# Reordering VectorE and ScalarE work at the end of the input stage, and beginning six output tiles in the recurrent stage

## The diff under test

`LORA_AT` puts the two low rank products of pair 0 at steps 30 and 42 of unit 16 (before: step 48 of it, step 3 of unit 17), `KK_AT` the norm sums and their way back at steps 3 and 21 of unit 17 (before: 6 and 30), and the last S5 outputs begin at step 6 and come evenly. VectorE copies the third S5 kernel ahead of the third states, and does `gelu_out` in the middle of `s5_outs`. ScalarE forms the low ranks ahead of the shifts of keys and values, and copies tile 16 out later. Six output tiles (4, 0, 1, 2, 3, 5) are begun before `XA[:, 3]` is there, instead of four; six of their products stand in `end` of the last pair, and seven instead of four behind the squares. The group norm of the last pair moves to PSUM bank 7.

```diff
--- before.py
+++ after.py
@@ -28,7 +28,7 @@
 KEYS = 80
 EXPM05 = 0.6065306597126334
 GELU_C = 0.7978845608028654
-LORA_AT, KK_AT = ((16, 48), (17, 3)), ((17, 6), (17, 30))
+LORA_AT, KK_AT = ((16, 30), (16, 42)), ((17, 3), (17, 21))
 GELU_ROOT = 0.044715 ** 0.5
 TWO_PI_HI, TWO_PI_LO = 6.28125, 0.0019353071795864769
 ROUND = 12582912.0
@@ -372,7 +372,7 @@
             return 2 if p == 0 else 0
 
         def ln_bank(p):
-            return 4 if p == NPAIR - 1 else 6
+            return 7 if p == NPAIR - 1 else 6
 
         def active(l):
             return [g for g in range(3) if LEVELS[g] > l]
@@ -698,9 +698,9 @@
             S5_AT = {(7, 3): (s5_transposes, 0), (8, 3): (s5_ends, 0), (8, 30): (s5_kernel, 0), (10, 3): (s5_transposes, 1),
                      (10, 30): (s5_ends, 1), (11, 21): (s5_kernel, 1), (12, 3): (s5_transposes, 2), (12, 30): (s5_ends, 2),
                      (13, 12): (s5_kernel, 2), (14, 30): (s5_transposes, 3), (15, 3): (s5_ends, 3), (15, 21): (s5_kernel, 3)}
-            for j5, at in enumerate(((11, 6), (13, 15), (15, 24), (17, 9))):
+            for j5, at in enumerate(((11, 6), (13, 15), (15, 24), (17, 6))):
                 for j in range(4):
-                    S5_AT[at[0], at[1] + 3 * j + (3 if j5 == 3 and j > 1 else 0)] = (s5_y, j5, j)
+                    S5_AT[at[0], at[1] + 3 * j] = (s5_y, j5, j)
             S5_AT[LORA_AT[0]], S5_AT[LORA_AT[1]] = (wa, 0, 0), (wa, 0, 1)
             S5_AT[KK_AT[0]], S5_AT[KK_AT[1]] = (kk, 0), (kk_back, 0)
 
@@ -1047,6 +1047,32 @@
                     ln_mean(p - 1)
                 sample_end(p)
 
+            def slot_in(s):
+                pe.wait_ge(ring_in[s % RING], ring_base[s % RING] + 16 * (s // RING + 1))
+
+
+            EARLY_TILES, LAST_K = 6, NPAIR - 1
+            early = iter([(j, k) for j in (4, 0, 1, 2, 3, 5) for k in AB_ORDER if k != LAST_K])
+
+            def mixer_ready(k):
+                pe.wait_ge(*((x5_ready, k - 3) if k >= 4 else (ab_out, k + 1)))
+
+            def out_tile(j, k):
+                s = SLOT0["out"] + j // 2
+                wt = ring[s % RING].rearrange("p (k c) -> p k c", k=KT)[:, k, (j % 2) * P:(j % 2 + 1) * P]
+                if k == AB_ORDER[0] and j % 2 == 0:
+                    slot_in(s)
+                if k == AB_ORDER[0] and j == 0:
+                    pe.wait_ge(gh_ready, 2 * NPAIR)
+                mixer_ready(k)
+                return mm(PS[:, j, 0:ND], wt, XA[:, k], start=(k == AB_ORDER[0]), stop=(k == LAST_K))
+
+            def beside_end(n):
+                for _ in range(n):
+                    step = next(early, None)
+                    if step:
+                        out_tile(*step)
+
             def end(p):
 
                 nxt, prev = p + 1 < NPAIR, p > 0
@@ -1060,35 +1086,15 @@
                 else:
                     glu(0)
                 tile_gh(p, 1)
+                if not nxt:
+                    beside_end(3)
                 if prev:
                     gate(p - 1)
                 if nxt:
                     bonus(p + 1)
+                else:
+                    beside_end(3)
                 outputs_in(p)
-
-            def slot_in(s):
-                pe.wait_ge(ring_in[s % RING], ring_base[s % RING] + 16 * (s // RING + 1))
-
-
-            EARLY_TILES, LAST_K = 4, NPAIR - 1
-            early = iter([(j, k) for j in range(EARLY_TILES) for k in AB_ORDER if k != LAST_K])
-
-            def mixer_ready(k):
-                pe.wait_ge(*((x5_ready, k - 3) if k >= 4 else (ab_out, k + 1)))
-
-            def out_tile(j, k):
-                s = SLOT0["out"] + j // 2
-                wt = ring[s % RING].rearrange("p (k c) -> p k c", k=KT)[:, k, (j % 2) * P:(j % 2 + 1) * P]
-                if k == AB_ORDER[0] and j % 2 == 0:
-                    slot_in(s)
-                mixer_ready(k)
-                return mm(PS[:, j, 0:ND], wt, XA[:, k], start=(k == AB_ORDER[0]), stop=(k == LAST_K))
-
-            def beside_end(n):
-                for _ in range(n):
-                    step = next(early, None)
-                    if step:
-                        out_tile(*step)
 
             def rwkv():
                 for p in range(NPAIR):
@@ -1104,7 +1110,7 @@
                 ln_mean(NPAIR - 1)
                 beside_end(3)
                 ln_squares(NPAIR - 1)
-                beside_end(4)
+                beside_end(7)
                 ln_back(NPAIR - 1)
                 beside_end(4)
                 gate(NPAIR - 1)
@@ -1442,20 +1448,20 @@
                 ends(3)
                 act.dma_start(W2[:, :], w2a2).then_inc(lowrank_in, 16)
                 gelu_square(2)
-                evac_in(15)
                 gelu_tanh(2)
                 act.wait_ge(hs_ready, 4)
                 mix_shift(12, TL[:, 0])
+                evac_in(15)
+                low_ranks()
                 act.wait_ge(unit_evac, 16)
                 mix_shift(4, RKV[:, 1])
-                low_ranks()
                 mix_shift(8, RKV[:, 2])
-                evac_in(16)
                 low_rank(0, 0)
                 rate_in(0)
-                mix_shift(0, RKV[:, 0], D0)
                 squares(0)
                 low_rank(0, 1)
+                evac_in(16)
+                mix_shift(0, RKV[:, 0], D0)
                 decays(0)
                 mix_shift(13, TL[:, 1], D0)
                 evac_in(17)
@@ -1858,7 +1864,7 @@
                 tt(m1t[1], t[2], t[3], A).then_inc(m1t_ready, 1)
                 dve.wait_ge(m1t_ready, j5 + 1)
 
-            def s5_outs(j5):
+            def s5_outs(j5, between=None):
 
                 pr = slice(4 * j5, 4 * j5 + 4)
                 shape = (P, 4, L5 + 1, 16)
@@ -1867,6 +1873,8 @@
                 t = tmps((4, L5 + 1, 16))
                 tt(t[0], a[0], b[0], M)
                 tt(t[1], a[1], b[1], M)
+                if between:
+                    between(j5 - 2)
                 tt(t[2], a[0], b[1], M)
                 o(tt(t[3], a[1], b[0], M))
                 if j5 > 1:
@@ -2118,14 +2126,12 @@
                 s5_kernel(1)
                 s5_states(1)
                 gelu_arg(0)
-                s5_outs(2)
-                gelu_out(0)
+                s5_outs(2, gelu_out)
                 s5_powers(3)
+                s5_kernel(2)
                 s5_states(2)
-                s5_kernel(2)
                 gelu_arg(1)
-                s5_outs(3)
-                gelu_out(1)
+                s5_outs(3, gelu_out)
                 s5_states(3)
                 s5_kernel(3)
                 gelu_arg(2)
@@ -2136,10 +2142,11 @@
                 last_columns(0, 10)
                 mix_in(3, 8, RKV[:, 2]).then_inc(mixed, 1)
                 decay_sums(0)
-                mix_in(4, 0, RKV[:, 0], D0).then_inc(r_mixed, 1)
                 rates(0)
                 kk_bounded(0)
+                mix_in(4, 0, RKV[:, 0], D0).then_inc(r_mixed, 1)
                 dve.wait_ge(decay_exp, 1)
+                dve.wait_ge(r_mixed, 1)
                 reads(0)
                 kk_inverse(0)
                 bonus_terms(0)
```

## What the kernel has to compute

```python
def ab_layer(x, g_norm, p, shift_prev, s_rwkv, h_re, h_im):
    z = rms_norm(x, g_norm) @ p['w_in']                       # the input stage
    oa, shift_new, s_new = rwkv7_mix(z[..., :A_COLS], shift_prev, s_rwkv, p)
    ob, hr, hi = s5_mix(z[..., A_COLS:], h_re, h_im, p)
    y = x + jnp.concatenate([oa, ob], axis=-1) @ p['w_out']   # the eight output tiles
    return y, s_new, shift_new, hr, hi

def rwkv7_mix(za, shift_prev, s0, p):
    zs = za + p['mu'] * (z_prev - za)
    r, k, v, wl, al, gl = jnp.split(zs, cuts, axis=-1)
    w = -jax.nn.softplus(-(p['w0'] + jnp.tanh(wl) @ p['w2'])) - 0.5   # low rank products
    a = jax.nn.sigmoid(p['a0'] + al @ p['a2'])
    ...
    def step(S, inp):                                         # 64 x 64 state per head
        sa = jnp.einsum('bhvk,bhk->bhv', S, -kk_t)
        S = S * w_t[:, :, None, :] + sa[..., None] * b_t[:, :, None, :] + v_t[..., None] * k_t[:, :, None, :]
        return S, jnp.einsum('bhvk,bhk->bhv', S, r_t)
    ...
    o = ((o - mu) * lax.rsqrt(var + LNX_EPS)).reshape(bsz, t, D_A) * p['lnx_w'] + p['lnx_b']
    return (o + bonus) * g, za[:, -1], s_final

def s5_mix(u, h0_re, h0_im, p):     # diagonal complex scan, then
    y = jax.nn.gelu(y)
    y = y * jax.nn.sigmoid(y @ p['w_glu'])
```

## The kernel as it stood

| what | value |
|---|---|
| time before, median of 3 runs | 574.62 us (572.2 to 575.46) |
| profiled execution: its time, span of its slowest core (core 1) | 577.46 us, 575.7 us |
| spans of cores 0 to 7 | 572.1, 575.7, 568.4, 565.4, 571.9, 565.4, 569.1, 564.7 us |
| mean granted clock of cores 0 to 7 | 0.982, 0.985, 0.994, 0.994, 0.985, 0.994, 0.994, 0.994 |
| core 1 busy: PE, DVE, ACT, POOL | 544.1 (95%), 256.9 (45%), 159.0 (28%), 13.9 us (2%) |
| core 1, granted clock at 108 to 112, 112 to 116, 116 to 124, 124 to 132 us | 1.00, 0.86, 0.86, 1.00 |

### One profiled run, no edit

The page is one execution under the profiler, slowest core; times in us unless marked ns, Lnnn a source line. Parts: engine busy times, 40 slices in busy tenths (PEclk is TensorE's granted clock), DMA queues, the critical chain, the costliest instruction groups (busy, mean ns, idle before and its releaser), DMA issues.

```text
span 575.7 us, 19894 instructions; the slowest of 8 cores (564.7 to 575.7 us)
## 1 busy us (share of the span) xinstructions
PE 544.1 (95%) x9062; PEld 487.5 (85%) x9062; DVE 256.9 (45%) x780; ACT 159.0 (28%) x424; POOL 13.9 (2%) x15
## 2 busy tenths in 40 slices
PE   4999999699999999999999999999999998999898
PEld 3788888576778878878778999999999968999898
DVE  2599997974667686685412211100000682211000
ACT  3600233126364654634303211100000143111000
POOL 0000000000101010010000000000000000000000
PEclk9999999989999999999959999999999999999999
DMA  8987533034022000000088999999999775999600
GB/s 208 318 278 234 122 101 100 6 114 117 26 20 51 3 6 3 5 6 3 6 241 291 312 332 349 339 342 321 332 344 342 261 264 171 316 339 342 232 14 13
DMA packets 35252, 104.02 MB, mean 181 GB/s; under 512 B 18144, under 2 KB 21568, under 8 KB 24032
## 3 DMA queue, kind: packets, MB, share of 16 engines
q1 hardware_dynamic: 31136, 100.23, 53.7%
q10 hardware_dynamic: 3968, 2.48, 1.5%
q0 software_dynamic: 64, 0.03, 0.0%
HBM read 100.16 MB, written 2.80 MB: 179 GB/s over the span
## 4 chain that ended last, share of the span: by engine, by line
PE 81%; DVE 8%; issue 6%; DMA 2%; POOL 2%; ACT 1%; SPq 0%; POOLq 0%; DVEq 0%; ACTq 0%
PE PS L1150 28%; PE PS L579 15%; PE PS L1152 14%; PE PS L872 3%; PE PS L796 2%; DMA XF<-in_xT 2%; PE PS L553 2%; PE PS L891 2%; PE PS L653 1%; PE PS L893 1%; POOL KN L499 1%; PE PS L1164 1%; PE PS L770 1%; PE PS L807 1%; PE PS L910 1%
## 5 line engine op out<-in xcount | busy, mean ns | idle before, releaser
L2341 DVE TENSOR_TENSOR XR<-PS,XR 128x144 f32<-128x144 f32 (+1 forms) x32 | 8.6, 274 | 109.1 <-PE PS L1150 66.9
L2350 DVE SCALAR_TENSOR_TENSOR H<-PS,RSTD 128x144 f32<-128x144 f32 (+1 forms) x64 | 17.5, 274 | 86.6 <-PE PS L1150 66.9
L1640 ACT ACTIVATE H<-H 128x144 f32<-128x144 f32 (+1 forms) x64 | 18.9, 296 | 87.7 <-DVE H L2350 87.5
L579 PE MATMUL PS<-XN,WB 128*128 128x256 f32 (+2 forms) x192 | 40.6, 360 | 0.0
L579 PEld LDWEIGHTS PS<-XN,WB 128*128 128x128 f32 x192 | 32.4, 190 | 5.0 <-issue 0.6
L579 PE MATMUL PS<-XN,EX 128*128 128x256 f32 (+1 forms) x128 | 32.4, 407 | 0.0
L1630 ACT ACTIVATE XG<-XR,PR 128x144 f32<-128x144 f32 (+1 forms) x24 | 9.5, 395 | 77.2 <-DVE XR L2341 77.1
L1150 PE MATMUL PS<-XG,WB 128*128 128x144 f32 (+1 forms) x224 | 29.0, 286 | 0.1
L579 PEld LDWEIGHTS PS<-XN,EX 128*128 128x128 f32 x128 | 24.8, 199 | 4.6 <-issue 0.2
L1150 PEld LDWEIGHTS PS<-XG,WB 128*128 128x128 f32 x224 | 27.8, 190 | 0.7 <-issue 0.2
L1499 ACT ACTIVATE TT<-PS 128x512 f32<-128x512 f32 (+1 forms) x40 | 20.4, 551 | 19.1 <-PE PS L893 18.8
(11 more groups left out here) (465 smaller groups left out, 1184.7 us busy)
## 6 DMA issues: line engine op xcount, KB each, us to landing
WB<-in_wd SPq DMA_DIRECT2D x20, 1024.0 KB, 10.4
RB<-in_wd SPq DMA_DIRECT2D x17, 1024.0 KB, 12.4
WR<-in_wd SPq DMA_DIRECT2D x10, 1024.0 KB, 12.9
XF<-in_wd SPq DMA_DIRECT2D x10, 1024.0 KB, 11.3
RX<-in_wd SPq DMA_DIRECT2D x8, 1024.0 KB, 13.6
EX<-in_wd SPq DMA_DIRECT2D x5, 1024.0 KB, 9.5
WB<-in_w SPq DMA_DIRECT2D x4, 1024.0 KB, 18.7
SC<-in_wd SPq DMA_DIRECT2D x4, 1024.0 KB, 15.7
```

What stands on the lines that cost most here:

```text
L579: last = mm(out, wt[:, k, wc], x[:, k, lo:hi], start=(k == 0), stop=(k == KT - 1))
L1640: fn(H[:, i, 0:n_cols], H[:, i, 0:n_cols], ACT.Square).then_inc(h_ready, 1)
L2350: stt(H[:, i, 0:n_cols], PS[:, bank, 0:n_cols], 0.0, RD[:, 0:n_cols], ALU.max, M).then_inc(tile_evac, 1)
```

## Timing with the edit

The kernel now needs 1.6% less time.

| | before | after |
|---|---|---|
| time, median of 4 runs each | 575.04 us | 564.03 us (563.19 to 565.65) |
| ratio after to before, 95% interval | | 0.9844 (0.9802 to 0.9885) |
| profiled execution, span of its slowest core | 575.7 us | 563.7 us |
| mean span of the eight cores, same execution | 569.1 us | 558.8 us |

The ratio is some 9 us of 575 (6.6 to 11.4 by its interval); the two medians are 11 us apart. The time fell into the predicted range, near its middle.

What follows compares the result with a forecast made beforehand. TensorE was taken to set the time where the change acts, VectorE and ScalarE mattering only through its waits. Terms: 3.4 + 1.5 + 0.9 - 0.3 + 1.5 + 3.5 = 10.5 us, from 574.6 to 564 us, range 558 to 570 us.

Steps and rivals of the forecast that it cites:

- The wait before the transpositions: Input stage: TensorE idles 3.39 us before the fourth S5 transposition for a bank VectorE's third kernel copy clears; copying earlier saves 3.4 us.
- The clock behind that wait: Core 1, 112 to 116 us: granted clock sags to 0.86; without the sag an estimated 1.5 us comes back.
- The low rank products sooner: Products 18 steps sooner, so their chain no longer ends behind the input products; about 0.9 us saved before the recurrent stage.
- The GELU product between: Moving a GELU product into the outputs that the kernel product waits for costs about 0.3 us.
- Six output tiles begun: End of recurrent stage: products begun earlier fill idle time, 0.59 and 0.56 us plus perhaps 0.4 us, so 1.5 us.
- The granted clock at the end of the recurrent stage: Drop (0.57 on core 1, 288 to 304 us) costs about 6 us; removed in over half of executions, 3.5 us on average.
- The way to no gain that was feared: Products placed sooner find inputs late, TensorE pauses anew, clock falls longer: 577 us; slower by over 0.5% given 0.04.

## Review

### Why the prediction was right, and which terms were off

**The main cause** is the third S5 kernel copy, moved ahead of the third state scan on VectorE. Alone it took the kernel from 572.77 to 567.4 us (ratio 0.9882), more than half of all (0.9844); the changed kernel with that one line put back was 6 us slower (572.71 against 566.54 us). TensorE had stood still for 3.39 us in front of the fourth S5 transpositions, whose PSUM bank that copy empties.

**The wait before the transpositions, 3.4 us: right.** The way from the kernel product in front of them was 11.98 us on every core before and is 8.43 us now on the cores at full clock, 3.55 us less.

**What follows from the same copy: missed.** The transfer of the Toeplitz rows (the S5 kernel laid out anew for TensorE) also starts behind it, and core 3 waited 0.92 us for them at 120.70 us. The prediction read core 1 alone, which didn't show that wait; its TensorE was at half clock behind the transpositions and came there later. With the copy moved alone the next part, up to the recurrent stage, took 37.6 to 37.8 us on all cores, against 38.8 at best before.

**The clock behind that wait, 1.5 us: right in kind, oversized on core 1.** The clock did come back with the wait gone: of 16 traced cores that waited over 3 us there, 13 fell to half clock around the end of the wait, and of the 40 cores of kernels with the copy first none did. But the mean of the granted clock on core 1, 0.86, was turned into time as if nothing stood behind it, and a TensorE that is slow there comes later to waits that it would have had anyway. Core 1 took 39.3 us from the transpositions to the recurrent stage and the cores at full clock 38.8: 0.5 us (1.6 on core 2, and 4.0 on core 4, whose drop comes further on). This term on core 1 and the one before come to 1.6 us together, so the sum held by one error against the other.

**The low rank products sooner, 0.9 us: too small, and partly given back.** Only the last wait of the chain was counted, not the 0.69 and 0.16 us in front of it. (Of the two products the first comes 18 steps sooner, the second 9.) With them placed sooner the input stage was 1.7 us shorter than with the copy alone; a new wait of 0.41 us for ScalarE opened at the start of the recurrent stage, in the changed kernel too, and in the time (ratios 0.9854 and 0.9882 to the kernel before) the gain isn't resolved.

**The GELU product between, 0.3 us of cost: right, if a little high.** TensorE's wait before the third kernel product grew from 1.58 to 1.80 us.

**Six output tiles begun, 1.5 us of filled idle time: right in kind, somewhat small.** From the start of the recurrent stage to the MLP it took 154.5 us with that part alone against 157.0 us, and 155.4 us in the changed kernel. The time itself, 572.28 against 572.77 us, doesn't resolve it.

**The granted clock at the end of the recurrent stage, 3.5 us: the step that failed.** The prediction took the 6 us by which two cores were behind, and gave rather more than half of it to the change. In the profiled execution the drop is gone. But the time goes by the slowest of eight cores, and without this drop another core is nearly as late. Over the timed runs the slowest core stood 3.9 and 4.9 us above the mean core before, and 3.0 and 4.1 us after: about 0.9 us gained, not 3.5. Even this isn't shown to be the six products' doing: with the copy alone, which has none of them, the distance was 3.2 us, and with the whole recurrent part alone 4.5. That part, with no such drop on any core of its trace, gained nothing that the time shows (ratio 0.9978).

Whether the six products keep the clock up stays open. The changed kernel without them had the drop on two cores of its trace and took 567.45 us, against 564.03 and 566.54 us with them; its mean core was as fast. Nor is a drop needed for a slow core: with the copy alone the slowest core of the trace (566.0 us) had a clock of 1.000 all through, and the fastest 557.1 us. The slow one came to the third kernel product 3.8 us later and took 4.3 us more from the MLP on.

Together: 5.1 us from the copy, 1.2 to 1.7 from the low rank orders, 1.6 to 2.4 from the output tiles and 0.9 from the slowest core make 8.8 to 10.1 us, and the ratio (0.9844 of 575 us) says 9. That 564 us met the measured 564.03 so closely is in part luck: the same kernel took 566.54 us when it was run again, and in the forecast of 10.5 us too much for the clock stood against too little for the waits.

The way to no gain that was feared, new pauses of TensorE at new places, came to the 0.41 us above and 0.2 us before the third kernel product.

The Trainium skill, "TensorE: Matmul & The Clock Gate", Part 1, says that the clock's monitor runs free of the kernel, so that the same kernel shows a different cold stretch from run to run. The traces agree, and show it from core to core too: in one execution of the kernel before, core 3 had its drop in front of the transpositions and core 1 behind them. The changed kernel had one at the third kernel product on three cores of its first trace and on one of its second.

### What to carry to other kernels

When a copy out of PSUM frees a bank for the engine that bounds the kernel, put it ahead of any long work of its own engine that nobody waits for yet, and follow everything else that hangs on it, transfers too: here one swapped line gave more than half of the whole gain. Read waits on several cores before adding them up, because a core at a low clock hides them. Price a lowered clock by the arrival at the next wait and, where the slowest of many cores counts, by what the next slowest would still have.

### What the runs showed of the hardware that was not expected

A half-clock stretch in front of a wait cost nothing here. On core 3 before, the stretch from the third kernel product to the transpositions:

```profile
98.46:110.44 11.98, 11.58 (x173) 8.83 (x173) 11.37 (x38) 1.15 (x5) 0.00 (x0) 0.72 0.01 1
...
110.44 1.06 PE L595 MATMUL PS<-CS,M1T 128*128 128x128 f32 x8 [0.40 <-issue]
```

Its clock was 0.72 and its wait 0.40 us; core 1 had full clock and waited 3.39 us; both needed 11.98 us. After the change there is no wait to hide in. Core 6 of the changed kernel has the drop in the same place (the middle line is its stretch from 104 to 108 us, at a clock of 0.50):

```profile
101.13 0.67 PE L617 MATMUL PS<-XF 128*32 128x128 f32 x16 [1.81 <-DVE XF L1884]
...
104.00:108.00 4.00, 4.00 (x75) 3.10 (x72) 3.90 (x9) 0.54 (x3) 0.00 (x0) 0.50 0.09 22
...
112.51 1.04 PE L595 MATMUL PS<-CS,M1T 128*128 128x128 f32 x8
```

That is 11.38 us where cores at full clock take 8.43, and it is the slowest core of that execution, to which it also adds a third kernel product 2.4 us later than on core 4. Cores 4 and 5 take 11.28 and 9.76 us for the same way. Removing a wait thus made the drops that remain, behind the 1.8 us wait for the third kernel product, dearer than they were. Moving the copy removed the drops behind the old wait and not these: they stood on five of eight cores before, on none with the copy alone, and on three in the changed kernel.
